# A two-layer streaming encoder: one pass plan for all cores, or two plans chosen by core number

### What is the reference?

```python
D_MODEL, SEQ, BATCH, CHUNK, D_FF = 1024, 4096, 4, 64, 2816
def swiglu_ffn(h, w1, w3, w2):
    return (jax.nn.silu(h @ w1) * (h @ w3)) @ w2
def conv_pool_mixer(h, ...):          # layer 0
    z = h @ w_in                      # 1024 -> 1536: a_val, a_gate, u
    a = a_val * sigmoid(a_gate); a = depthwise_causal_conv(a, 31) + dw_b
    a = silu(layernorm(a, ln_g, ln_b))
    p = (trailing_mean(u, 2/4/8/16) - u) @ pool_w * pool_scale
    return concat([a, p]) @ w_out
def hgrn2_mixer(h, w_in, lb, ...):    # layer 1, 8 heads of 128
    q, f_raw, i, g = split(h @ w_in, 4)
    f = lb + (1 - lb) * sigmoid(f_raw); k = 1 - f; bc = cumsum(log f)   # within chunks of 64
    def step(S, (qt, kt, vt, bt)):    # once a chunk
        o = tril(decayed q k^T) v + (qt * exp(bt)) S
        S = exp(b_last) * S + (kt * exp(b_last - bt))^T vt
    return (head_rmsnorm(o) * gn_g * silu(g)) @ w_out
for layer in range(2):
    h = h + mixer(rmsnorm(h)); h = h + swiglu_ffn(rmsnorm(h), ...)
return rmsnorm(h)
```

### What was edited?

`MODES` is replaced by two plans. Each entry is one pass: its kind and the tokens of its two column blocks. The whole program of each engine is built twice, once for each plan, and every engine branches once on the core's number. Even cores compute the first 2816 tokens of their sequence in full passes; odd cores run state passes over the same 2816 tokens and full passes over the other 1280. Every width of 512 in the passes becomes the width of the block; the multiplication of the state by a flag goes, and the correction at the start of a sequence is made only in a pass that begins at token 0.

```diff
-MODES = ("state", "state", "full", "full")
+SPLIT = 2816
+PLANS = (
+    (("full", 512, 512), ("full", 512, 512), ("full", 384, 384)),
+    (("state", 512, 512), ("state", 512, 512), ("state", 384, 384), ("full", 384, 256), ("full", 384, 256)),
+)
...
+        def passes(plan, known, slots):
+            modes = [p[0] for p in plan]
+            n_of = [p[1:] for p in plan]
+            t0_of = [sum(sum(p[1:]) for p in plan[:m]) for m in range(len(plan))]
+            tiles = lambda m, s: n_of[m][s] // 128
+            rows = lambda m: sum(n_of[m]) // 128
...
+            cols = lambda m, s: slice(s * n_of[m][0], s * n_of[m][0] + n_of[m][s])
...
-                        ins = k_sum(ps[:, ba, :], lambda k: wa[:, k, :], lambda k: hn[:, k, hncols(s)])
+                        ins = k_sum(ps[:, ba, 0:n_of[m][s]], lambda k: wa[:, k, :], lambda k: hn[:, k, hncols(m, s)])
...
-                    for pr in range(4):
+                    for pr in range(tiles(m, s)):
...
-                dve.tensor_tensor(t16, src[:, HL:HL + 16], inv[:, m, g, :], ALU.mult)
+                if t0_of[m] == 0:
+                    dve.tensor_tensor(t16, src[:, HL:HL + 16], inv[:, g, :], ALU.mult)
...
-                    if m == last_state:
-                        w.wait_ge(s_S, m, 1, 3, 0, 1)
-                        w.wait_ge(c_in, "par")
-                        dve.tensor_single_scalar(St, St, sflag[:, 0:1], ALU.mult)
...
-                for tt in range(-1, T // 128):
+                for tt in range(-1, rows(m)):
...
+        both = [passes(plan, known and known[i], slots and slots[i]) for i, plan in enumerate(PLANS)]
+        def of_core(e, k):
+            core = e.partition_id()
+            with e.If((core & 1) == 0):
+                both[0][0][k](e)
+            with e.Else():
+                both[1][0][k](e)
...
-                block.tensor(pe_program)
+                block.tensor(lambda pe: of_core(pe, 1))
```

More of the change, by code:

```diff
@@ L94, in build @@
     w2 = dram("ffn_w2", [2, DFF, D])
-    y = nc.dram_tensor("y", [NFULL * T, D], F32, kind="ExternalOutput").ap()
+    y = nc.dram_tensor("y", [SPLIT, D], F32, kind="ExternalOutput").ap()
     with contextlib.ExitStack() as stack:
@@ L242, in build @@
[L242 to L256, removed]
@@ L466, in pe_program @@
-                        for g in range(2):
-                            banks.free_at(pso[g], s_o, m, s, pr, g)
-                    if full:
-                        for h in range(8):
-                            b = bank("gn", m, s, h)
-                            w.wait_ge(e_sq, m, s)
-                            pe.matmul(ps[:, b, :], onesb, kt[:, h, :], start=True, stop=True).then_inc(e_mm.h, e_mm.mark(m, s, h))
-                            banks.free_at(b, e_ac, m, s, "ln", h)
-                if not full:
-                    continue
@@ L492, in act_program @@
-        def act_program(act):
-            w = Waits(act)
-            def norm(key, src, n, ready, free, nch=8):
-                for r in ready:
-                    w.wait_ge(*r)
-                for c in range(nch):
-                    i, left = sq_ring.take(*key, c)
+                                for h in range(8):
+                                    ins = pe.matmul(quad(pds[h // 4])[:, h % 4, :], kTt[hc, pr, h * 128:(h + 1) * 128],
+                                                    itok[hc, pr, h * 128:(h + 1) * 128], start=True, stop=True, skip_group_check=True)
@@ new lines, in pe_program @@
+                                ins.then_inc(s_ds.h, s_ds.mark(m, s, pr, half))
+                                for g in range(2):
+                                    banks.free_at(pds[g], s_S, m, s, pr, half, g)
+                                if half == 0:
+                                    for h in range(8):
+                                        w.wait_ge(s_mk, m, s, pr, h // 4)
+                                        pe.matmul(quad(pso[h // 4])[:, h % 4, :], itok[:, pr, h * 128:(h + 1) * 128], scb[:, h, :],
+                                                  start=h % 4 == 0, stop=False, skip_group_check=True)
@@ new lines, in pe_program @@
+                                if (m, s, pr, half) != (fulls[0], 0, 0, 0):
+                                    w.wait_ge(s_Sb, *step_before(m, s, pr, half))
+                                elif m:
+                                    w.wait_ge(s_Sb, "handed")
+                                else:
+                                    w.wait_ge(c_dve, "S")
+                                for h in range(8):
+                                    ins = pe.matmul(quad(pso[h // 4])[:, h % 4, hc], Sbf[:, h, :], qt[:, h, pr * 128 + half * 64:pr * 128 + (half + 1) * 64],
+                                                    start=False, stop=half == 1, skip_group_check=True)
@@ new lines, in pe_program @@
+                                ins.then_inc(s_qS.h, s_qS.mark(m, s, pr, half))
+                            for g in range(2):
+                                banks.free_at(pso[g], s_o, m, s, pr, g)
+                        if full:
+                            for h in range(8):
+                                b = bank("gn", m, s, h)
+                                w.wait_ge(e_sq, m, s)
+                                pe.matmul(ps[:, b, 0:n], onesb, kt[:, h, 0:n], start=True, stop=True).then_inc(e_mm.h, e_mm.mark(m, s, h))
+                                banks.free_at(b, e_ac, m, s, "ln", h)
@@ new lines, in pe_program @@
+                    if not full:
+                        continue
+                    out_proj(m, 1, og, ((e_og, m, 1, 7),))
+                    for s in range(2):
+                        norm((m, "ffn", 1, s), n_of[m][s])
+                    ffn(m, 1)
+                    for s in range(2):
+                        norm((m, "fin", 0, s), n_of[m][s])
+                        for tl in range(tiles(m, s)):
+                            for half in range(2):
+                                b = bank("y", m, s, tl, half)
+                                w.wait_ge(n_hn, m, "fin", 0, s, 7)
+                                for c in range(4):
+                                    ins = pe.transpose(quad(b)[:, c, :], yT[:, half * 4 + c, tl * 128:(tl + 1) * 128], ident)
+                                ins.then_inc(t_mm.h, t_mm.mark(m, s, tl, half))
+                                banks.free_at(b, t_cp[half], m, s, tl)
@@ new lines, in act_program, with norm, norm_pair, ffn @@
+            def act_program(act):
+                w = Waits(act)
+                def norm(key, src, n, ready, free, nch=8):
+                    for r in ready:
+                        w.wait_ge(*r)
+                    for c in range(nch):
+                        i, left = sq_ring.take(*key, c)
+                        if left:
+                            w.wait_ge(*left)
+                        act.activation(sqr[:, i, 0:n], src[:, c, :], AF.Square).then_inc(n_sq.h, n_sq.mark(*key, c))
+                        sq_ring.free_at(i, n_mm, *key, c)
+                    w.wait_ge(n_mm, *key, nch - 1)
+                    if free:
+                        w.wait_ge(*free)
+                    b = banks.of[("norm", *key)]
+                    act.activation(rstd[:, 0:n], ps[:, b, 0:n], AF.Ln, bias=EPS, scale=1.0 / (nch * 128)).then_inc(n_ln.h, n_ln.mark(*key))
+                    w.wait_ge(n_ln, *key)
+                    act.activation(rstd[:, 0:n], rstd[:, 0:n], AF.Exp, scale=-0.5).then_inc(n_rs.h, n_rs.mark(*key))
+                def norm_pair(m, kind, l, ready, free):
+                    norm((m, kind, l, 0), hT[:, :, cols(m, 0)], n_of[m][0], ready(0), free)
+                    norm((m, kind, l, 1), hT[:, :, cols(m, 1)], n_of[m][1], ready(1), (n_hn, m, kind, l, 0, 7))
+                def ffn(m, l):
+                    norm_pair(m, "ffn", l, lambda s: [(res, m, "mix", l, 7, s)], (n_hn, m, "mix", l, 1, 7))
+                    n = 0
+                    for j in range(NJ):
+                        for s in range(2):
+                            w.wait_ge(f_mm, m, l, j, s, "a")
+                            if n >= 4:
+                                w.wait_ge(f_h1, m, l, (n - 4) // 2, (n - 4) % 2)
+                            act.activation(tmp[:, n % 4, 0:n_of[m][s]], ps[:, banks.of["up_a", m, l, j, s], 0:n_of[m][s]], AF.Silu).then_inc(f_si.h, f_si.mark(m, l, j, s))
+                            n += 1
+                w.wait_ge(c_dve, "lb")
+                act.activation(lb, lb, AF.Sigmoid).then_inc(c_act.h, c_act.mark("lb"))
+                w.wait_ge(c_dve, "S")
+                for m in range(NP):
+                    full = modes[m] == "full"
+                    for tt in range(-1, rows(m)):
+                        for half in range(2):
+                            w.wait_ge(x_tr, m, tt, half)
+                            pt = quad(banks.of["x", m, tt, half])
+                            if tt < 0:
```

(203 more changed lines are left out.)

1175 lines of the change are left out of this document (478 added, 697 removed).

### What did one profiled run look like?

The page is one execution under the profiler, slowest core; times in us unless marked ns, Lnnn a source line. Parts: engine busy times, 40 slices in busy tenths (PEclk is TensorE's granted clock), DMA queues, the critical chain, the costliest instruction groups (busy, mean ns, idle before and its releaser), DMA issues.

```text
span 3497.5 us, 38822 instructions; the slowest of 8 cores (3455.9 to 3497.5 us)
## 1 busy us (share of the span) xinstructions
PE 2725.7 (78%) x14304; PEld 1323.3 (38%) x14304; DVE 1239.1 (35%) x1575; ACT 939.4 (27%) x1444; POOL 559.5 (16%) x625
## 2 busy tenths in 40 slices
PE   5769995587998648699975559986779986566997
PEld 3324443332443433234433334433324433432443
DVE  2641124454212445431135442112632124554112
ACT  3231123422211342221044432103231114443111
POOL 1012121001211200112121202110012112110210
PEclk8889997698999869899986769996989998677998
DMA  6057697215668741368783726673057679563864
GB/s 94 1 49 73 64 92 68 55 13 49 61 65 86 70 70 13 34 60 81 74 84 38 73 25 64 63 85 97 7 49 67 63 73 86 48 58 30 75 62 82
DMA packets 720422, 209.87 MB, mean 60 GB/s; under 512 B 713328, under 2 KB 713584, under 8 KB 720240
## 3 DMA queue, kind: packets, MB, share of 16 engines
q0 software_dynamic: 712320, 179.87, 55.2%
q1 hardware_dynamic: 7920, 27.50, 2.4%
HBM read 378.77 MB, written 8.39 MB: 111 GB/s over the span
## 4 chain that ended last, share of the span: by engine, by line
PE 64%; DVE 16%; ACT 9%; DMA 6%; issue 5%; DVEq 0%; ACTq 0%; SPq 0%; POOLq 0%
PE ps L278 55%; PE ps L362 4%; DVE hn L662 3%; DMA w<-ffn_w 3%; DMA xs<-xp 2%; DVE Cb L770 2%; DVE St L819 1%; PE ps L329 1%; DVE St L823 1%; PE ps L273 1%; DVE diag L685 1%; ACT sqr L502 1%; ACT FL L602 1%; ACT Sbf L626 1%; DVE tA L697 1%
## 5 line engine op out<-in xcount | busy, mean ns | idle before, releaser
L278 PE MATMUL ps<-hn,w 128*128 128x512 bf16 (+1 forms) x6400 | 1364.0, 375 | 36.4 <-DVE hn L662 36.4
L278 PEld LDWEIGHTS ps<-hn,w 128*128 128x128 bf16 x6400 | 606.9, 100 | 775.7 <-issue 104.6
L864 POOL DMA_DIRECT2D w<-ffn_w x312 | 295.2, 947 | 1413.9 <-PE ps L278 1409.3
L278 PE MATMUL ps<-h,w 128*128 128x512 bf16 x2112 | 471.0, 385 | 27.3 <-DMA w<-ffn_w 25.7
L678 DVE TENSOR_TENSOR h<-ps,tmp 128x512 bf16<-128x512 f32 x264 | 182.5, 691 | 725.8 <-PE ps L278 725.8
L524 ACT ACTIVATE tmp<-ps 128x512 f32<-128x512 f32 x264 | 157.7, 597 | 755.5 <-PE ps L278 755.4
L668 DVE TENSOR_TENSOR hT<-hT,ps 128x512 f32<-128x512 f32 x192 | 131.9, 687 | 569.7 <-PE ps L278 569.7
L502 ACT ACTIVATE sqr<-hT 128x512 bf16<-128x512 f32 x256 | 137.0, 615 | 684.9 <-DVE hT L668 673.3
L278 PEld LDWEIGHTS ps<-h,w 128*128 128x128 bf16 x2112 | 208.0, 99 | 289.3 <-issue 51.5
L864 POOL DMA_DIRECT2D w<-hg_w_in x192 | 169.4, 889 | 553.9 <-PE ps L278 553.1
L362 PE MATMUL ps<-a_bf,diag 128*128 128x512 bf16 x992 | 236.1, 398 | 28.2 <-DVE mu L743 28.2
(11 more groups left out here) (119 smaller groups left out, 1864.7 us busy)
## 6 DMA issues: line engine op xcount, KB each, us to landing
w<-ffn_w POOLq DMA_DIRECT2D x264, 256.0 KB, 5.2
w<-hg_w_in POOLq DMA_DIRECT2D x192, 256.0 KB, 6.9
w<-ffn_w POOLq DMA_DIRECT2D x48, 704.0 KB, 9.7
xs<-xp SPq DMA_DIRECT2D x36, 512.0 KB, 4.2
w<-cp_w_in POOLq DMA_DIRECT2D x48, 256.0 KB, 6.5
w<-cp_w_out POOLq DMA_DIRECT2D x32, 256.0 KB, 8.8
y<-yst SPq DMA_DIRECT2D x16, 512.0 KB, 2.6
w<-hg_w_out POOLq DMA_DIRECT2D x16, 256.0 KB, 5.5
```

The lines of the kernel that those rows point to most:

```text
L278: ins = pe.matmul(out, lhs(k), rhs(k), start=k == 0, stop=k == nk - 1)
L864: pool.dma_start(out=out, in_=src.rearrange("(kc p) m -> p kc m", p=128)).then_inc(landed[i].h, landed[i].mark(*key, by=16))
```

### How long did it take before?

| what | value |
|---|---|
| time, median of 3 runs | 3494.91 us (3494.48 to 3612.41) |
| the profiled execution | 3499.02 us; spans of the cores 3455.9 to 3497.5 us |
| granted TensorE clock of the cores, share of full | 0.864 to 0.874 |
| busy on the slowest core (core 7): TensorE, VectorE, ScalarE, GpSimd | 78%, 35%, 27%, 16% |
| share of the chain that ended last: TensorE, VectorE, ScalarE, DMA, issue | 64%, 16%, 9%, 6%, 5% |
| weight fetches (software queue) | 179.87 MB, 55.2% of the 16 DMA engines' span |
| fetches of the six FFNs (two state, four in full passes) | 264 of 256 KB and 48 of 704 KB: 44 and 8 an FFN |
| fetches of layer 1's mixer, its output projection apart | 192 of 256 KB: 32 a state pass, 64 a full pass |
| building the tap matrices of the convolution (VectorE) | 32 of 4286 ns, 136.8 us |

### Did it help?

Run time went down by 4.6%.

The changed kernel took 3329.81, 3335.25, 3334.62 and 3340.25 us, against 3494.48 and 3494.91 us before: the ratio is 0.954, with a 95% interval of 0.952 to 0.957. The prediction was 3300 us, in a range of 3215 to 3395. In the profiled execution the four odd cores' spans were 3317.6 to 3328.0 us and the even cores' 3103.3 to 3108.9.

What follows compares the result with a forecast made beforehand. The prediction took the odd cores' sum of passes to set the end, with short FFNs DMA-bound: 1277 + 490 + 2 x 772 = 3311 us, against 3115 for even cores. It predicted 3300 us, 3215 to 3395.

Steps and rivals of the forecast that it cites:

- The sum of passes: Whole core: passes run one after another, so odd cores take 1277 + 490 + 2 x 772 = 3311 us, even cores 3115.
- The premium for short passes: Full passes of 640 tokens on odd cores: about 772 us each, against 694 by tokens, since weights are fetched anew.
- layer 0's mixer: Short full pass: 160 us, 227 before, because eight tap matrices keep VectorE busy and don't shrink with tokens.
- layer 1's mixer: Short full pass: 212 us instead of 191, because its 64 weights, 16.8 MB, are fetched whatever the tokens.
- output projection, norms and final stage: Short full pass: these remaining stages together take 60 us.
- The reason given for the FFN: FFN at 640 tokens: 17.3 MB at 105 GB/s takes 165 us against 141 of matmuls, so DMA-bound; 170 with norm.
- The way to slower: Short full passes: weights at 78 GB/s, TensorE's clock falls, 900 us each, odd core 3570; slower by over 2%: 0.02.

### Why was the prediction right, and where its reasons were wrong?

**Main cause: 768 tokens of full work moved from the odd to the even cores.** The kernel before ended with the odd cores' two full passes of 1024 tokens (2220 us). Now an odd core does, in their place, a state pass of 768 (498.8 us) and two full passes of 640 (775.5 and 777.0 us), 2051 us: 169 us less, the whole difference of the two profiled spans (3497.5 and 3328.0). With two plans but the split left at 2048 tokens, so that the even cores lost only their useless passes, the time was still 3462.2 us (one run), 19 to 37 below the kernel before, and the slowest odd core's two full passes took 2189 us. Set against that run, about 137 of the 169 us are the moved tokens. The other 32 it had with the two plans alone: every odd core was then about as fast as the fastest one before, for a reason that no run separated.

**The sum of passes was right.** It was forecast as 1277 + 490 + 2 x 772 us and measured as 1276.7 + 498.8 + 775.5 + 777.0. Even cores were put at 3115 us and ended at 3103 to 3109. The odd cores set the end, as forecast. The 17 us that the sum fell short lie in the state pass of 768 (9 us) and the short full passes (4 and 5).

**The premium for short passes was right in size.** By tokens a full pass of 640 would take 694 us; 772 was forecast and 776 measured. Stage by stage: layer 0's mixer 160 forecast, 160 and 168 measured; FFN 170 forecast, 169 to 173 measured; layer 1's mixer 212 forecast, 221 and 220 measured; output projection, norms and final stage 60 forecast, 50 measured. That the pass came out within 5 us is partly luck: 8 or 9 us too few for layer 1's mixer stand against 10 too many for the last term.

**The reason given for the FFN was wrong.** The step was: 17.3 MB at the fastest rate seen, 105 GB/s with the DMA engines full, is 165 us, so the short FFN turns from TensorE-bound to DMA-bound. That rate was no ceiling: in a pass of 256 tokens the same fetches moved at 147 GB/s, with a DMA share of 1.50 in place of 1.10. And the 172 us were not a matter of rate: with three slots for the w2 tiles in place of two, every byte still fetched, each short FFN took 155.7 us (111 GB/s for its 17.3 MB), TensorE busy for 150 of them. In the first half of the FFN TensorE hardly waited (busy 99.9 of 101 us). In the second half a tile of 704 KB could be fetched only when one of two slots came free, its landing took 9.0 us (median), and the other slot's tile held TensorE for 6.15 us only. At 1024 tokens a tile lasted 9.67 us, about as long as its fetch, and a third slot was worth 3 to 7 us an FFN. That 165 us by the rate came near the measured 172 was chance.

The 17 us that the third slot gave back to the second short FFN of core 3's fourth pass, the first short full one, have two parts. TensorE waited for w2 three times, 11.3 us in all. Behind each wait its granted clock was lower: 0.69 and 0.78 in the next tile and 0.88 over the last two tiles together, which took 8.79, 7.83 and 13.79 us where one tile at the full clock takes 6.15. That is another 6 us or so.

Over most of such an FFN's first half, 732 matmuls without a wait, a matmul of 320 columns on average took 135.5 ns at a granted clock of 1.00 (2.4 GHz). The Trainium skill, page "TensorE: Matmul & The Clock Gate", section "Wait — 56ns, not 53.3ns?", gives for matmuls back to back the columns at 2.4 GHz plus about 2.5 ns, which makes an estimate of 135.8 ns for 320. The trace agrees.

**Layer 1's mixer was 8 to 9 us longer than forecast, and for other reasons than weights alone.** With half of each fetch left out it fell, output projection included, from 246 and 244 us to 237 and 238, and TensorE then waited for no weights in it. By tokens it would take 213, so the other 25 us are not fetches. About half of them are waits of TensorE for other engines that shrank less than the tokens (by tokens a wait would be 0.625 of the one before): for the decayed keys `khat` of VectorE 44 us in the first short pass after 65 before, for `kt` of ScalarE 13.6 after 16.1, for its `FL` 6.5 after 2.1. The longest of them, before and after (us in total, times, longest):

```profile
PE ps L416 <- DVE khat L796: 65.4, 4, 16.4
...
PE ps L443 <- DVE khat L831: 44.3, 4, 13.0
```

TensorE's clock is a small part: its mean over the stage was 0.72, and 0.71 before. Behind such a wait the first two groups of eight projection matmuls in the block of 256 tokens both ran at a granted clock of 0.50, 1.2 GHz (1.73 and 1.72 us, so under 1 us lost in each); in a block of 512 before only the first did (3.41 us, the next 1.76 at the full 2.4 GHz). What the rest is was not separated by a run.

**Layer 0's mixer: right number, partly wrong reason.** The forecast held that eight tap matrices that don't shrink keep it long. With four of the eight left out the stage lost 4 to 5 of 17 us, so most of the building is hidden. Its other excess was not tried; TensorE's longest wait in the stage, for `cvb` of VectorE, stayed at 17 us after 18 with 1024 tokens.

**The way to slower** (weights landing at 78 GB/s, short passes of 900 us) did not come: a short pass needs more bytes a second, and got 92 to 103 GB/s in its FFNs.

### What carries over to other kernels?

Where cores do unlike work, sum each core's passes and move tokens until the sums are near; what a shorter pass costs beyond its share has to be read stage by stage. A rate seen in a trace may be only what the kernel asked for, and a forecast that takes it for a limit needs a stretch in which nothing else held the queue back: look at whether a wait for data lies between tiles of one small ring, and compare the fetch's landing time with how long the other slots last at the new tile width. A ring deep enough for wide tiles may be too shallow for narrow ones, and a wait costs TensorE more than its own length when the granted clock is lower behind it.

### What was unexpected?

- The share of the DMA engines' busy time goes above 1 (1.50 at 147 GB/s), so a share near 1 doesn't mean a full queue.
- In the kernel before, one core of each pair ended 13 to 33 us after the other, in each of four runs (3479.3 and 3454.0 us, for example), though both run the same passes. With two plans and the split at 2048, the even cores done at 2220 us, all odd cores ended within 3453.3 to 3460.7 us, like the faster ones of before. What the pair shares was not tried.
- Behind waits of 3.1 to 4.2 us between w2 tiles TensorE's matmuls got slower too: in the fourth pass's second FFN the same 44 took 8.79 us (granted clock 0.69) and 7.83 us (0.78). Where half of the bytes were fetched, no wait was longer than 1.4 us, the clock stayed at 1.00, and they took 6.15 us. It is not so each time: in other short FFNs the clock stayed at 1.00 behind two waits of 2.7 us and fell to 0.78 behind one of 2.3 us.
